# A hybrid decoder step: VectorE's low weight halves, the projections and ScalarE's state copies take earlier places in each mixer group

**Profiler page.** The page is one execution under the profiler, slowest core; times in us unless marked ns, Lnnn a source line. Parts: engine busy times, 40 slices in busy tenths (PEclk is TensorE's granted clock), DMA queues, the critical chain, the costliest instruction groups (busy, mean ns, idle before and its releaser), DMA issues.

```text
span 1001.1 us, 16531 instructions
## 1 busy us (share of the span) xinstructions
PE 898.1 (90%) x5345; PEld 683.0 (68%) x5345; DVE 584.1 (58%) x1092; ACT 416.0 (42%) x714; POOL 164.9 (16%) x214
## 2 busy tenths in 40 slices
PE   6589899988989898998959999998999999999996
PEld 4378878878878887888849997774444444444474
DVE  2686777788787877868786542345242333333454
ACT  2457664564757556465765331243111111011142
POOL 0035233241422424142310000020000000000000
PEclk9879997999999899899969999988999999999998
DMA  7144461726437282542818522953999999999401
GB/s 202 43 120 128 121 183 42 215 68 166 117 78 204 63 215 68 155 127 70 230 52 228 168 63 64 353 226 115 375 386 393 379 390 384 390 383 380 141 1 47
DMA packets 208603, 188.54 MB, mean 188 GB/s; under 512 B 8000, under 2 KB 166392, under 8 KB 208568
## 3 DMA queue, kind: packets, MB, share of 16 engines
q1 hardware_dynamic: 207352, 187.12, 58.5%
q10 hardware_dynamic: 1216, 0.98, 0.4%
HBM read 176.88 MB, written 11.21 MB: 188 GB/s over the span
## 4 chain that ended last, share of the span: by engine, by line
PE 61%; DVE 15%; issue 11%; ACT 6%; POOL 2%; DVEq 1%; DMA 1%; POOLq 0%; SPq 0%; ACTq 0%
PE bank L1769 12%; PE bank L1797 6%; PE bank L1725 6%; PE bank L1633 5%; PE bank L1732 4%; PE bank L1466 3%; PE bank L1817 3%; PE bank L1468 3%; PE bank L1467 3%; PE bank L1662 3%; PE bank L1539 2%; PE bank L1637 2%; DVE cv L1076 2%; DVE wlo L1009 2%; DVE arena L1194 2%
## 5 line engine op out<-in xcount | busy, mean ns | idle before, releaser
L1466 PE MATMUL bank<-h_hi,whi 128*128 128x288 f32 x640 | 204.6, 320 | 25.1 <-DVE wlo L1009 25.0
L1467 PE MATMUL bank<-h_lo,whi 128*128 128x288 f32 x640 | 196.3, 307 | 0.0
L1468 PE MATMUL bank<-h_hi,wlo 128*128 128x288 f32 x640 | 195.8, 306 | 0.0
L1466 PEld LDWEIGHTS bank<-h_hi,whi 128*128 128x128 f32 x640 | 127.9, 200 | 36.6 <-DVE wlo L1009 31.7
L1363 DVE TENSOR_TENSOR xT<-xT,bank 128x288 f32<-128x288 f32 x128 | 49.5, 449 | 152.3 <-PE bank L1732 152.3
L1467 PEld LDWEIGHTS bank<-h_lo,whi 128*128 128x128 f32 x640 | 128.3, 200 | 0.9
L1468 PEld LDWEIGHTS bank<-h_hi,wlo 128*128 128x128 f32 x640 | 127.7, 200 | 0.0
L722 ACT ACTIVATE whi<-wb 128x1024 fp32r<-128x1024 f32 x82 | 87.0, 1062 | 89.3 <-PE bank L1468 76.6
L1009 DVE TENSOR_TENSOR wlo<-wb,whi 128x1024 fp32r<-128x1024 f32 x82 | 107.0, 1305 | 23.6 <-ACT whi L722 16.5
L936 ACT ACTIVATE Gs<-bank 128x512 f32<-128x512 f32 x16 | 9.6, 598 | 144.5 <-PE bank L1769 144.5
L1633 PE MATMUL bank<-br_hi,whi 128*128 128x288 f32 x192 | 52.9, 302 | 8.4 <-ACT br_hi L863 6.9
(11 more groups left out here) (369 smaller groups left out, 1561.7 us busy)
## 6 DMA issues: line engine op xcount, KB each, us to landing
wb<-in_w SPq DMA_DIRECT2D x80, 1024.0 KB, 8.4
wb<-in_w_in SPq DMA_DIRECT2D x80, 512.0 KB, 4.0
wb3a<-in_w SPq DMA_DIRECT2D x16, 1024.0 KB, 8.7
arena<-in_state_ssd SPq DMA_DIRECT2D x16, 512.0 KB, 5.7
out_new_ssd_s<-arena SPq DMA_DIRECT2D x16, 512.0 KB, 5.9
wb<-in_w_br_ssd SPq DMA_DIRECT2D x16, 512.0 KB, 4.2
wb<-in_w_br_lru SPq DMA_DIRECT2D x8, 512.0 KB, 4.2
wb<-in_w_out SPq DMA_DIRECT2D x8, 512.0 KB, 3.9
```

Source lines behind the costliest of these rows:

```text
L1466: mm(bP[i % 2][:, 0:T], hi, h_hi[:, k, :], start=(k == 0), stop=False)
L1467: mm(bP[i % 2][:, 0:T], hi, h_lo[:, k, :], start=False, stop=False)
L1468: ins = mm(bP[i % 2][:, 0:T], lo, h_hi[:, k, :], start=False, stop=(k == KC - 1))
```

**Starting point.**

| what | value |
| --- | --- |
| time, median of 3 runs | 999.81 us (995.57 to 1000.09) |
| span of the profiled execution | 1001.1 us |
| busy over the span: PE, DVE, ACT, POOL | 898.1, 584.1, 416.0, 164.9 us |
| mean granted TensorE clock | 0.939 of full speed |
| `wlo` splits in the mixer (L1009) | 82 of 1305 ns mean |
| `whi` splits in the mixer (L722) | 82 of 1062 ns mean |

**Reference program.**

```python
h = rmsnorm(x, g_mix)
proj = h @ w_in                     # 256 prompt + 32 sample tokens, 1024 -> 10272 columns
u, _ = causal_dwconv(lru_in, ...)   # RG-LRU branch: conv, two gates, a scan
hs, _ = rg_lru(u, ...);  y_a = hs * gelu(lru_gate)
xbc = silu(causal_dwconv(xbc, ...)) # SSD branch: chunks of 128 tokens, 8 groups of 4 heads
dt = softplus(dt_raw + dt_bias)
y_diag = einsum(cb, decay, x);  y_off = einsum(C, s_prev, exp(cum))
y_b = grouped_rmsnorm((y_ssd + D * xs) * silu(z), g, 8)
merged = sigmoid(gate_a) * (y_a @ w_br_lru) + sigmoid(gate_b) * (y_b @ w_br_ssd)
x = x + merged @ w_out
x = x + hier_moe(rmsnorm(x), ...)   # 16 experts, 2 per token
x = x + sigmoid(rmsnorm(x) @ w_ple_gate) * e
```

**Patch.** It only moves instructions within the programs of three engines; none is added or dropped. VectorE: `small` 4 to 8 each stand one place earlier, ahead of the convolution (or the first token copy) that they followed, and `small` 9 ahead of `tokens(2)`. TensorE: projections 6 to 9 move one place forward, and `y_diag(2)` goes behind `state_T(0, 1)`. ScalarE: `evac` 3 and 4 go ahead of the SiLU that they followed, the two `zs` evacuations are wound around `silu(3)`, `raw(7)` goes ahead of the LRU gates, `from_T(4)` ahead of the stack copies and the roots, and `from_T(8)` ahead of `evac(g, 10)`.

```diff
--- before.py
+++ after.py
@@ -782,19 +782,23 @@
 
                 act.wait_ge(YO_ready.sem, YO_ready.at(g, 0))
                 act.wait_ge(y_done.sem, y_done.at(g, 0))
-                silu(0)
-                evac(g, 2)
-                silu(1)
-                evac(g, 3)
-                silu(2)
-                evac(g, 4)
-                silu(3)
-                for j in range(2):
+                def gate_z(j):
                     act.wait_ge(projected.sem, projected.at(g, 6 + j))
                     large(g, 7 + j)
                     if j == 0:
                         act.wait_ge(lru_tail.sem, lru_tail.at(g, 0))
                     ch.tell(act_f(zs[:, j, :], bP[(5 + j) % 2][:, 0:T], ACT.Silu), proj_free, 6 + j)
+
+                silu(0)
+                evac(g, 2)
+                evac(g, 3)
+                silu(1)
+                evac(g, 4)
+                silu(2)
+                gate_z(0)
+                silu(3)
+                gate_z(1)
+                raw(7, gl[:])
 
                 act.wait_ge(Y_ready.sem, Y_ready.at(g, 1))
                 ch(act_f(rr[:], bY[0][:, 0:T], ACT.Sigmoid, bias=par[:, ds(g + C_BA, 1)]))
@@ -813,11 +817,11 @@
 
                 decay(0)
                 decay_rows(1)
-                raw(7, gl[:])
                 decay(1)
                 raw(8, ga[:, ds(g, 1), :].rearrange("p o t -> p (o t)"))
                 decay_rows(2)
                 decay(2)
+                from_T(4, sprev[:], 256)
                 act.wait_ge(xdte_ready.sem, xdte_ready.at(g, 3))
                 act_f(bS, btok[0:3 * NS, 2, :], ACT.Copy).then_inc(stack_hi.sem, 1)
                 act_f(xS, xdte[0:3 * NS, 2, :], ACT.Copy).then_inc(stack_hi.sem, 1)
@@ -825,14 +829,13 @@
                 ch.tell(act_f(TT[:], TT[:], ACT.Sqrt), m_ready, 1)
                 if not first:
                     root(g)
-                from_T(4, sprev[:], 256)
                 from_T(5, sT[:, 0:4, :].rearrange("p b n -> p (b n)"), 512)
                 from_T(6, sT[:, 4:8, :].rearrange("p b n -> p (b n)"), 512)
                 raw(9, gb[:, ds(g, 1), :].rearrange("p o t -> p (o t)"))
                 from_T(7, sT[:, 0:4, :].rearrange("p b n -> p (b n)"), 512)
+                from_T(8, sT[:, 4:8, :].rearrange("p b n -> p (b n)"), 512)
                 if not last:
                     evac(g, 10)
-                from_T(8, sT[:, 4:8, :].rearrange("p b n -> p (b n)"), 512)
                 ch.tell(act_f(gl[:], gl[:], ACT.Gelu_apprx_tanh), gelu_ready, 1)
                 ch(act_f(cv[1][:, 0:1], cv[1][:, 1:2], ACT.Silu))
                 act.wait_ge(y_done.sem, y_done.at(g, 1))
@@ -1125,23 +1128,23 @@
                     t4 = t.rearrange("p (h q) -> p h q", h=4)
                     ch.tell(v.tensor_tensor(t4, t4, bCB[0:n, t0:t0 + n].unsqueeze(1).to_broadcast([n, 4, n]), ALU.mult), W_ready, c + 1)
 
+                small(g, 4)
                 conv(g, 1, C_SW, 32, C_SB, 2 * g + 1)
-                small(g, 4)
+                small(g, 5)
                 conv(g, 2, C_SW, 32, C_SB, g + 16)
-                small(g, 5)
+                small(g, 6)
                 conv(g, 3, C_SW, 32, C_SB, g + 24)
-                small(g, 6)
+                small(g, 7)
                 conv(g, 4, C_LW, 8, C_LB, g)
-                small(g, 7)
+                small(g, 8)
                 tokens(0)
                 diff(0)
-                small(g, 8)
                 tokens(1)
                 diff(1)
+                small(g, 9)
                 tokens(2)
 
                 weights(0)
-                small(g, 9)
                 weights(1)
                 diff(2)
                 dve.wait_ge(lru_act.sem, lru_act.at(g, 1))
@@ -1549,7 +1552,7 @@
                        start=True, stop=True).then_inc(ready.sem, 1)
 
 
-                for i in range(2, 6):
+                for i in range(2, 7):
                     proj(g, i)
 
                 pe.wait_ge(silu_done.sem, silu_done.at(g, 4))
@@ -1560,7 +1563,7 @@
                 token_major(0)
                 pe.wait_ge(dg_ready.sem, dg_ready.at(g, 1))
                 cum_rows(0)
-                proj(g, 6)
+                proj(g, 7)
 
                 pe.wait_ge(gate_landed, g * 32 + 32)
                 pe.wait_ge(conv_done.sem, conv_done.at(g, 5))
@@ -1569,9 +1572,9 @@
                 mm(bY[1][:, 0:T], wg[:, 1, :], u[:], start=True, stop=True).then_inc(Y_ready.sem, 1)
                 token_major(1)
                 cum_rows(1)
-                proj(g, 7)
+                proj(g, 8)
                 token_major(2)
-                proj(g, 8)
+                proj(g, 9)
                 cum_rows(2)
 
                 pe.wait_ge(xdte_ready.sem, xdte_ready.at(g, 1))
@@ -1579,14 +1582,13 @@
                 mm(bT[:, 0:256], btok[:, 0, :], xdte[:, 0, :], start=True, stop=True).then_inc(T_ready.sem, 1)
                 pe.wait_ge(Y_free.sem, Y_free.at(g, 1))
                 y_diag(0)
-                proj(g, 9)
                 y_diag(1)
                 state_T(0, 0)
                 pe.wait_ge(YO_free.sem, YO_free.at(g, 0))
                 for j in range(2):
                     mm(bYO[:, 160 * j:160 * j + P], sprev[:, j * P:(j + 1) * P], xbc[3][:, P:2 * P], start=True, stop=True)
+                state_T(0, 1)
                 y_diag(2).then_inc(Y_ready.sem, 1)
-                state_T(0, 1)
 
                 pe.wait_ge(xdte_ready.sem, xdte_ready.at(g, 3))
                 pe.wait_ge(CU_free.sem, CU_free.at(g, 3))
```

**Forecast.** VectorE's own chain was taken to bound each group: 1.8 us shorter less a 1.2 us split leaves 0.6, plus 0.4 us less waiting gives 1.0 us a group, 8 us in all; likeliest 991 us, between 977 and 1000.

**Outcome.** Change in run time: +1.4%.

The changed kernel takes 1012.07 us (median of 4 runs, 1009.08 to 1022.55) against 998.8 us for the kernel before (median of 4 runs, one more than in the table of before): a ratio of 1.014 with a 95% interval of 1.0098 to 1.0182. It is slower by 1.4%, where 991 us was forecast.

What follows compares the result with a forecast made beforehand.

Steps and rivals of the forecast that it cites:

- TensorE's idle time is what the change goes for, but VectorE's chain sets the group.: Mixer: TensorE idles 6.8 us of a 58.5 us group; recovering all would give 952 us, but VectorE's chain prevents that.
- The waits in question: TensorE's mixer waits for a low half, the previous state's copy and the last transposed states: 21.9 + 14.3 + 11.4 = 47.6 us.
- The stretch from the first token copy to the reciprocal gets 1.8 us shorter.: VectorE's 16.9 us stretch per group: a 1.43 us high-half wait goes, though token differences and gate start about 1 us later.
- One more split, 1.2 us, comes ahead of the token copy.: VectorE, before the first token copy: an extra 1.22 us split takes 1.2 of the 1.8 us gained elsewhere, leaving 0.6.
- VectorE's stretch of 41.6 us behind the reciprocal: Norm reciprocal to first token copy, nearly without idle time; only some 0.4 us of waiting for state products goes.
- -1.0 us was forecast: VectorE's loop, each group: 0.6 us plus 0.4 us less, 8 us in all.
- The rest of TensorE's idle time moves, in part to the second state transpose.: TensorE: remaining idle time moves to splits after the scan and the state transpose, whose bank is freed only after the roots.
- The strongest case for slower was later token copies that delay the decays and roots.: Delay exceeds the removed waits' gain by 0.7 us per group, about 1005 us; slower by over 0.5% had chance 0.11.
- the forecast of 8 us: Whole kernel: total gain forecast for the full change, 1.0 us in each group, giving 991 us.

**Why the prediction was wrong.**

The main cause of the slowdown is twofold, and the two parts hide each other. First, the change put ScalarE's 0.39 us copy of the previous state (`from_T(4)`) ahead of the roots, which made the group norm on VectorE late enough for a multiplication on GpSimd to hold it up. With that copy back behind the roots and projection 9 back between the diagonal products, the kernel took 995.0 us; with projection 9 back alone it took 1005.8 us. Second, moving projection 9 out of a group's tail (the transposes and small products at its end) left TensorE there longer at half clock and waiting: putting projection 9 back alone brought the kernel from 1012.1 to 1005.8 us. Below, a period is the time from one norm reciprocal to the next, and a quiet group is one whose period isn't lengthened by waits for TensorE.

Step by step:

- **TensorE's idle time is what the change goes for, but VectorE's chain sets the group.** Right for the quiet groups. The waits in question fell from 47.6 to 27.1 us, and yet the period of the quiet groups was 59.2 us, both in the changed kernel and with projection 9 back. It did not hold for the first group, which has no norm: at its end VectorE waited 8.5 us for TensorE's products, 5.5 us in the kernel before and 6.8 us with projection 9 back. Of the 9.7 us by which the span grew, 4.4 were lost before the first norm reciprocal, and 4.1 of them came back with projection 9.
- **The stretch from the first token copy to the reciprocal gets 1.8 us shorter.** Right in direction, too large: 16.9 us became 15.7 us, 1.25 us less. The missing 0.5 us is the reciprocal's wait behind the copy, 0.55 us instead of 0.09; with the copy back behind the roots the stretch was 15.2 us.
- **One more split, 1.2 us, comes ahead of the token copy.** Too high: from the LRU output to the first token copy 16.31 us became 17.04 us, 0.7 us more, since a wait of 1.00 us at the loop's head became one of 0.54 us.
- **The moves "take nothing out of" VectorE's stretch of 41.6 us behind the reciprocal "but some 0.4 us of waiting".** This step failed. The stretch was treated as a fixed sum of durations, but some durations in it depend on what GpSimd does at the moment, and what they would add was put at nothing. In a pair of quiet groups (period 58.48 us before, 59.23 after), reciprocal to split grew from 7.94 to 9.25 us and the split from 1.23 to 3.03 us, and the scan fell from 2.37 to 0.76 us: +1.31 + 1.80 - 1.61 = +1.50 us. With the shorter token stretch, -1.25, the split ahead, +0.73, and 0.25 us less waiting for the state product, the sum is +0.73 us, as measured (+0.75), where -1.0 us was forecast. The first scaling of the norm began 0.06 us ahead of GpSimd's multiplication of the states before, and 0.39 us behind it after. With projection 9 back and seven eighths of that multiplication left out, the scalings fell from 1.83 to 0.52 us at the same wait of the reciprocal.
- **The rest of TensorE's idle time moves, in part to the second state transpose.** The place was foreseen (2.26 us in a group, behind the roots) and taken to be harmless; this failed too. With a mean clock of 0.65 of full speed in the tail instead of 0.88, the tail grew from 14.2 to 19.4 us. Apart from the first group it stayed mostly hidden while the norm was late. With the norm's root put first alone, VectorE's norm was quick again, but it then waited 26.2 us in all for TensorE (9.5 in the changed kernel), and the kernel stayed at 1012.6 us; with projection 9 back as well it took 994.3 us.
- **The strongest case for slower was later token copies that delay the decays and roots.** Not what happened: the stretch from the token copies to the reciprocal got shorter, and the norm's root was delayed by a copy moved in front of it.

The rest of the change gives about what was forecast for all of it: without the moves of the state copy and of projection 9 the period was 57.2 to 58.0 us and the kernel 0.5% faster than before (ratio 0.9947), with a span shorter by 8.1 us. That doesn't bear out the forecast of 8 us, which was for the change with both moves in it.

Some things stay open. How the cost of moving projection 9 splits between the lower clock and the wait of 2.26 us was seen in one group only (about 4.4 and 2.0 us of a tail longer by 6.4 us); the clock was not varied by itself. It also varies from run to run: of the changed kernel's own runs one took 1009.1 us at a mean clock of 0.925 and one 1022.6 us at 0.897. Not tried alone were the state copy put back while projection 9 stays early, and the exchange of `y_diag(2)` with the second state transpose, before which the new wait stands.

The Trainium skill, page "SBUF — State Buffer", section "SBUF: two separate sides", says that VectorE and GpSimd share a pair of SBUF ports under an exclusive lock, and that a VectorE operation with two SBUF inputs, started second against a GpSimd operation that reads SBUF, waits for the whole GpSimd instruction. The trace agrees: the scaling, which reads `yb` and the norm row, took 0.52 us when it began 0.06 us ahead of GpSimd's multiplication and 1.83 us when it began 0.39 us behind it, and the reciprocal, with one input, took 1.95 us both when it began 0.06 us ahead of another GpSimd multiplication and when it began 0.40 us behind it.

**What to carry to other kernels.**

A chain of VectorE work beside GpSimd is not a fixed sum: before moving anything ahead of it, look how close its two-input operations start to GpSimd's, for here a copy of 0.39 us, moved ahead of the roots, cost 1.7 us in each of six groups (mean period 59.3 us with it there, 57.5 us with it back, projection 9 back in both). A dense projection that stands among small products and waits may be doing a second job; where it is moved away, look at the granted clock of the stretch that it leaves. When two limits lie close together, undo suspects in pairs: alone the earlier root gave nothing (1012.6 us), and with projection 9 back it gave 11.5 us (1005.8 to 994.3 us).

**What the runs showed of the hardware that was not expected.**

- The same scaling of 128x288 numbers took 0.52 us where it began 0.06 to 0.09 us ahead of GpSimd's multiplication, and 1.83 us where it began 0.39 to 0.41 us behind it. The same split of 128x1024 numbers took 1.22 or 3.03 us, and the scan 0.76 or 2.36 us. The split and the scan took turns at being held by one and the same GpSimd multiplication: in the quiet groups of both kernels it made one of them long, so that what was spared in one place was paid in the other.
- TensorE's granted clock was 1.2 GHz, half of full speed, for 10 to 14 us in one piece in the tail of most groups of the changed kernel, a stretch of transposes, four-column products and waits. In the kernel before, where projection 9 stood between the diagonal products, it was mostly 3.4 us at a time. In the changed kernel TensorE had waited 1.52 us for the previous state's copy before the clock fell, and it fell while TensorE stood again, 2.26 us, for the next copy; sixteen four-column products took 3.41 us at half clock and 1.84 us at full clock.
- VectorE's new order, without the matching orders of ScalarE and TensorE, cost 8% (1080.1 us): three in-order programs whose moves are only good together.
